# Hybrid decoder step: cached scores of the middle attention group by GpSimd and VectorE in place of TensorE, and a buffer of its own for the normalised retention rows

### What does this kernel compute?

```python
for g, (w, d) in enumerate(A_GROUPS):
    nk = w // d + 1
    dist = jnp.arange(nk) * d
    idx = buf_lens[g] + t0 + jnp.arange(qb)[:, None] - dist[None, :]
    kg = jnp.take(ext_k[g], idx, axis=1)
    vg = jnp.take(ext_v[g], idx, axis=1)
    s = jnp.einsum('bqhd,bqkhd->bhqk', qblk[:, :, g], kg) * scale - slopes * dist
    ...
# merged over the groups by softmax(lse)
# retention: rotary(q), rotary(k); o_r is normalised per head, times gn_g
```

### Which lines change?

The four middle tiles are no longer transposed and scored on TensorE in the retention heads; only the near tile is. In each attention head SyncE also loads the middle group's cached keys, GpSimd multiplies sixteen pieces of 128x1024 in place of eight, and adds the halves of ten of the products, so that VectorE sums 128x512 of those ten and 128x1024 of the other six. TensorE turns two more copies of the queries, and ScalarE copies them out. The last two sums of a head are done at the start of the next head. The normalised retention rows have their own buffer (`ro`), and GpSimd's rotation of the next head no longer waits for their transposes. Copies of one cache (`SPLIT_B`) go from the attention heads to the later stages.

```diff
+        ro = sb("ro", [P, TT, RV], F32, scope_b)
...
+            def middle_keys(h):
+                sp.wait_ge(far_summed, h * FAR_PIECES + 12)
+                settle(sp)
+                src = caches[1].rearrange("b (n m j) c h e -> j (b n) m c (h e)", n=4, j=4)
+                for j in range(4):
+                    sp.dma_start(far[j:P:4, 0:FAR_M, :], src[j, :, :, 0, bass.ds(h * DH, DH)]).then_inc(middle_in, 16)
             def far_keys(h, half):
-                if half == 0:
-                    sp.wait_ge(far_summed, h * FAR_PIECES + FAR_PIECES)
-                    settle(sp)
+                sp.wait_ge(far_summed, h * FAR_PIECES + (FAR_PIECES + 8 * half))
+                settle(sp)
                 src = caches[2].rearrange("b (n m q) c h e -> q (b n) m c (h e)", q=16, n=2)
-                for q in range(half * FAR_Q, (half + 1) * FAR_Q):
-                    sp.dma_start(far[q:P:DEC_T, :, :], src[q, :, :, 0, bass.ds(h * DH, DH)])\
-                        .then_inc(far_in, 16)
+                m = slice(half * FAR_M, (half + 1) * FAR_M)
+                for q in range(DEC_T):
+                    sp.dma_start(far[q:P:DEC_T, FAR_M:, :], src[q, :, m, 0, bass.ds(h * DH, DH)])\
+                        .then_inc(far_in[half], 16)
...
+            def cached_keys(h):
+                def summed(n):
+                    pool.wait_ge(far_summed, h * FAR_PIECES + (FAR_PIECES + n))
+                def product(out, of, n, halve=True):
+                    i = tt(out, far[:, of:of + FAR_PIECE, :], qrow[:, n:n + 1, :].to_broadcast([P, FAR_PIECE, DH]), ALU.mult)
+                    if halve:
+                        own.after(i)
+                        i = tt(out[:, :, 0:DH // 2], out[:, :, 0:DH // 2], out[:, :, DH // 2:DH], ALU.add)
+                    i.then_inc(far_prod, 1)
+                def middle(k):
+                    m = k * FAR_PIECE
+                    if k:
+                        summed((0, 1, 3, 9)[k])
+                    product(prod[:, :, :], m, 0, k > 0)
+                    product(far[:, m:m + FAR_PIECE, :], m, 1, k > 0)
+                def distant(side):
+                    pool.wait_ge(far_in[side], h * 128 + 128)
+                    for m in range(FAR_M, 2 * FAR_M, FAR_PIECE):
+                        product(far[:, m:m + FAR_PIECE, :], m, 2, side == 0)
                 pool.wait_ge(unit_free, h * A_UNITS + (3 + 10))
                 store_kv(h, 0)
+                pool.wait_ge(far_row, h * 2 + 1)
+                pool.wait_ge(middle_in, h * 64 + 64)
+                middle(0)
+                middle(1)
+                pool.wait_ge(far_row, h * 2 + 2)
+                distant(0)
+                middle(2)
                 pool.wait_ge(unit_free, h * A_UNITS + (3 + 23))
                 store_kv(h, 1)
+                middle(3)
+                distant(1)
+                summed(FAR_PIECES)
                 settle(pool)
+                for e in range(2):
+                    dst = fscr[0, bass.ds(h, 1), 4 * e:4 * e + 4, :].rearrange("h j (x m) -> x j (h m)", m=FAR_M)
+                    pool.dma_start(dst, fsum[:, 0, e * FAR_M:(e + 1) * FAR_M]).then_inc(far_out, 16)
+                dst = fscr[1, bass.ds(h, 1)].rearrange("h q (x m) -> x q (h m)", m=64)
+                pool.dma_start(dst, fsum[:, 1, :]).then_inc(far_out, 16)
+            with pool.Fori(0, H) as h:
+                own.enter(h, 10)
+                cached_keys(h)
+            own.leave(H)
...
-                pool.wait_ge(rt_done, r * 18 + 18)
                 rotation(r + 1)
...
+                    if u == 11:
+                        pe.wait_ge(unit_free, h * A_UNITS + (3 + 11))
+                        pe.wait_ge(o_read, h * QBLK + 1)
+                        for e in range(2):
+                            last = turn(bank[2][:, (2 + e) * P:(3 + e) * P], qdup[:, e, :])
+                        last.then_inc(far_turned, 1)
...
-            def transpose_tile(r, x, j):
-                if j == 0:
-                    pe.wait_ge(key_in, r * 64 + (32 * x + 32))
-                    settle(pe)
-                if j == 2:
-                    pe.wait_ge(unit_free, r * B_UNITS + (3 + U_B + 5 + 4 * x))
-                if j > 2:
-                    pe.wait_ge(key_copied, r * (2 * KTILES) + (KTILES * x + j - 2))
+            def turn_keys(r, x):
+                pe.wait_ge(key_in, r * 32 + (16 * x + 16))
+                settle(pe)
                 for h in range(H):
-                    last = turn(bank[KEY_BANK[j]][:, h * P:(h + 1) * P], keyslot[:, j, h * DH:(h + 1) * DH])
+                    last = turn(bank[2][:, h * P:(h + 1) * P], keyslot[:, h * DH:(h + 1) * DH])
                 last.then_inc(tg_done, 1)
...
-                    def score_tile(j):
-                        pe.wait_ge(key_copied, r * (2 * KTILES) + (KTILES * x + j + 1))
-                        g, variant = (0, 0) if j == 0 else (1, G + j - 1)
-                        for h in range(H):
-                            o = variant * TURNED + h * DEC_T
-                            last = pe.matmul(bank[4][quad(h), g * P:(g + 1) * P], qm[:, o:o + DEC_T],
-                                             keyt[j % KEYT][:, h * P:(h + 1) * P], start=(j < 2), stop=(j in (0, KTILES - 1)))
-                        last.then_inc(key_used, 1)
-                    for j in range(2, 4):
-                        transpose_tile(r, x, j)
+                    pe.wait_ge(key_copied, r * 2 + (x + 1))
                     pe.wait_ge(qm_done, r * 2 + (x + 1))
                     settle(pe)
-                    score_tile(0)
-                    score_tile(1)
-                    transpose_tile(r, x, 4)
-                    for j in range(2, KTILES):
-                        score_tile(j)
+                    for h in range(H):
+                        last = pe.matmul(bank[4][quad(h), 0:P], qm[:, h * DEC_T:(h + 1) * DEC_T],
+                                         keyt[:, h * P:(h + 1) * P], start=True, stop=True)
+                    last.then_inc(key_used, 1)
...
+                act.wait_ge(far_summed, h * FAR_PIECES + FAR_PIECES)
+                act.wait_ge(far_turned, h * 2 + 1)
+                act.activation(qrow[:, 0:2, :], bank[2][:, 2 * P:].rearrange("p (n e) -> p n e", e=DH), ACT.Copy)\
+                    .then_inc(far_row, 1)
...
+                act.wait_ge(far_turned, h * 2 + 2)
+                act.activation(qrow[:, 2, :], bank[2][:, P:2 * P], ACT.Copy).then_inc(far_row, 1)
...
+                def far_sum(n, h=h):
+                    dve.wait_ge(far_prod, h * FAR_PIECES + (n + 1))
+                    if n == 0 and not first:
+                        dve.wait_ge(far_out, h * 48)
+                        settle(dve)
+                    x = n // 8 * 4 + n % 4
+                    if n // 4 % 2 == 0:
+                        k, e = x // 2, x % 2
+                        src = far[:, k * FAR_PIECE:(k + 1) * FAR_PIECE, :] if e else prod[:, :, :]
+                        out = fsum[:, 0, e * FAR_M + k * FAR_PIECE:][:, 0:FAR_PIECE]
+                    else:
+                        m = FAR_M + x % 4 * FAR_PIECE
+                        src = far[:, m:m + FAR_PIECE, :]
+                        out = fsum[:, 1, x * FAR_PIECE:(x + 1) * FAR_PIECE]
+                    if 2 <= n < 12:
+                        src = src[:, :, 0:DH // 2]
+                    dve.tensor_reduce(out, src, AX.X, ALU.add).then_inc(far_summed, 1)
...
+                        if j == 0 and t in (0, 2) and not first:
+                            far_sum(14 + t // 2, h - 1)
...
+                rows(2, SPLIT_B, f * SPLIT_ROWS, SPLIT_ROWS)
...
+                    rows(2, SPLIT_B, KT_N * SPLIT_ROWS + 512 * (n - 2), 512)
```

More of the change, by code:

```diff
@@ L66 @@
 B_UNITS = 10
-A_TG, B_TG = 12, 10
+A_TG, B_TG = 12, 2
 U_B = H * A_UNITS
@@ L71 @@
 A_COPY_B = 5
-D_COPY_B = A_COPY_B - 2
 QUAD = P // H
 TURNED = H * DEC_T
-KTILES, TILES = 5, 13
-KEYT = 3
+TILES = 13
 VTILES = TILES + 1
 OWN = G * DEC_T
-OWN_AT, FAR_AT = 2 * P, 2 * P + OWN
-COLS = FAR_AT + P
-Q_VARIANTS = G + 4
+OWN_AT, FAR_AT = P, P + OWN
+COLS = FAR_AT + 2 * P
 SLOTS = ((0, 5), (5, 9), (9, 13))
-KEY_BANK = (2, 3, 0, 2, 3)
-FAR_Q = DEC_T // 2
+FAR_M = 32
+SPLIT_B, SPLIT_ROWS = A_COPY_B - 2, 127
 FAR_PIECE = 8
-FAR_PIECES = 64 // FAR_PIECE
+FAR_PIECES = 2 * 64 // FAR_PIECE
 ND_W = (384, 384, 256, 256)
@@ L124, in shape_constants @@
             for h in range(H):
-                to = far[h, q] if g == 2 else near[h, q, g]
-                to[:] = np.where(dist <= w, -slope[g, h] * dist, MASKED)
+                old[h, q, g] = np.where(dist <= w, -slope[g, h] * dist, MASKED)
                 own[h, q, g] = np.where(ok, -slope[g, h] * new, MASKED)
-    bias[:, :DEC_T, 0:OWN_AT] = near.reshape(H, DEC_T, OWN_AT)
+    bias[:, :DEC_T, 0:OWN_AT] = old[:, :, 0]
+    bias[:, :DEC_T, FAR_AT:] = old[:, :, 1:].reshape(H, DEC_T, 2 * P)
     bias[:, :DEC_T, OWN_AT:FAR_AT] = own.reshape(H, DEC_T, OWN)
@@ L249, in bass_hybrid_step @@
```

(135 more changed lines are left out.)

55 lines of the change are left out of this document (17 added, 38 removed).

### Where does the old version spend its time?

How to read it: one execution, slowest core, us unless ns; L and a number is a source line. 1 busy time by engine, 2 the same in 40 slices (tenths; PEclk the granted TensorE clock), 3 DMA queues, 4 the chain that set the end, 5 groups by cost and what they waited for, 6 DMA issues and landing times.

```text
span 859.9 us, 20014 instructions
## 1 busy us (share of the span) xinstructions
PE 838.1 (97%) x7644; PEld 804.0 (93%) x7644; DVE 445.5 (52%) x799; ACT 248.3 (29%) x370; POOL 206.6 (24%) x181
## 2 busy tenths in 40 slices
PE   7999999999999999999999999999999999999996
PEld 6999999999999999998889798898899999999996
DVE  4347834595438644683545444455473333333467
ACT  4123421441224403243232223312252222222200
POOL 0019201650138002923414205125100000000003
PEclk9999999999999999999999999999999999999999
DMA  7998979776995899676789597596958877777713
GB/s 235 214 252 316 328 197 234 281 273 220 200 364 170 280 197 275 227 270 238 269 321 333 201 390 270 205 387 213 415 171 292 276 241 257 269 264 271 258 50 111
DMA packets 162730, 220.02 MB, mean 256 GB/s; under 512 B 8576, under 2 KB 136320, under 8 KB 160960
## 3 DMA queue, kind: packets, MB, share of 16 engines
q1 hardware_dynamic: 157856, 206.05, 76.2%
q0 software_dynamic: 4176, 11.02, 3.9%
q10 hardware_dynamic: 656, 2.36, 0.7%
HBM read 206.68 MB, written 100.01 MB: 357 GB/s over the span
## 4 chain that ended last, share of the span: by engine, by line
PE 88%; DVE 3%; SPq 3%; DMA 2%; issue 2%; ACT 1%; POOL 1%; POOLq 0%; DVEq 0%; ACTq 0%
PE bank L769 22%; PE bank L771 21%; PE bank L770 21%; PE bank L764 6%; PE bank L799 5%; PE bank L1076 3%; PE bank L894 2%; PE bank L869 2%; SPq L413 2%; DMA raw<-in_w_in_dram 1%; PE bank L1128 1%; DMA xn<-in_x_prompt_dram 1%; SPq L453 1%; PE bank L1153 1%; PE bank L1029 1%
## 5 line engine op out<-in xcount | busy, mean ns | idle before, releaser
L769 PE MATMUL bank<-xh,wh 128*128 128x288 f32 x640 | 192.5, 301 | 0.6 <-DVE vn L1558 0.6
L771 PE MATMUL bank<-xh,wl 128*128 128x288 f32 x640 | 189.0, 295 | 0.0
L770 PE MATMUL bank<-xl,wh 128*128 128x288 f32 x640 | 188.9, 295 | 0.0
L769 PE MATMUL bank<-wh,xh 128*128 128x256 f32 x640 | 184.1, 288 | 0.6 <-DVE wl L1491 0.3
L771 PE MATMUL bank<-wh,xl 128*128 128x256 f32 x640 | 179.3, 280 | 0.0
L770 PE MATMUL bank<-wl,xh 128*128 128x256 f32 x640 | 179.3, 280 | 0.0
L1491 DVE TENSOR_TENSOR wl<-raw,wh 128x1024 fp32r<-128x1024 f32 (+1 forms) x104 | 129.8, 1286 | 11.7 <-ACT wh L1291 11.0
L769 PEld LDWEIGHTS bank<-wh,xh 128*128 128x128 f32 x640 | 121.3, 190 | 3.9 <-issue 2.5
L1291 ACT ACTIVATE wh<-raw 128x1024 fp32r<-128x1024 f32 (+1 forms) x104 | 101.7, 1018 | 78.1 <-PE bank L799 43.7
L769 PEld LDWEIGHTS bank<-xh,wh 128*128 128x128 f32 x640 | 120.9, 189 | 1.7 <-issue 1.2
L770 PEld LDWEIGHTS bank<-wl,xh 128*128 128x128 f32 x640 | 121.4, 190 | 0.2
(11 more groups left out here) (206 smaller groups left out, 1449.2 us busy)
## 6 DMA issues: line engine op xcount, KB each, us to landing
raw<-in_w_in_dram SPq DMA_DIRECT2D x128, 256.0 KB
out_dram<-in_cache_kv_w_dram SPq DMA_DIRECT2D x16, 2040.0 KB, 10.1
out_dram<-in_cache_kv_w_dram SPq DMA_DIRECT2D x32, 1020.0 KB, 9.6
cslot<-in_cache_kv_w_dram SPq DMA_DIRECT2D x24, 1024.0 KB, 8.7
far<-in_cache_kv_w_dram SPq DMA_DIRECT2D x32, 512.0 KB, 10.3
out_dram<-in_cache_kv_w_dram SPq DMA_DIRECT2D x20, 504.0 KB, 10.7
raw<-in_w_in_dram SPq DMA_DIRECT2D x16, 512.0 KB
keyslot<-in_cache_kv_w_dram SPq DMA_DIRECT2D x8, 1024.0 KB, 8.1
```

Source lines behind the costliest of these rows:

```text
L769: pe.matmul(out, lhs[0](k), rhs[0](k), start=(k == 0), stop=False)
L770: pe.matmul(out, lhs[0](k), rhs[1](k), start=False, stop=False)
L771: last = pe.matmul(out, lhs[1](k), rhs[0](k), start=False, stop=(k == n - 1))
```

### How long did it take before?

| what | value |
|---|---|
| median of 3 runs | 861.21 us (859.97 to 863.41) |
| the profiled execution, its own time | 861.55 us |
| its span in the trace | 859.9 us |
| granted TensorE clock, mean | 0.998 of full speed |
| busy: PE, DVE, ACT, POOL | 838.1, 445.5, 248.3, 206.6 us |
| start of one attention head's products on GpSimd to the next head's | 92.5 us |
| DMA, mean over the span | 256 GB/s |

### What happened to the run time?

The edit saved 0.72% of the run time.

The kernel after takes 854.74 us, the median of 4 runs (852.75 to 856.63), beside 861.05 us before, now the median of 4 runs too (859.97 to 863.41): a ratio of 0.9928, 95% interval 0.9915 to 0.9941. It is faster by 6.3 us, where 26 were forecast.

What follows compares the result with a forecast made beforehand. TensorE was taken to bound the kernel, busy for 838.1 of 859.9 us. The forecast took off 30 us, added 1 us for the new transposes and 3 us for new waits: 835 us, between 827 and 848.

Steps and rivals of the forecast that it cites:

- What TensorE saves: Key tiles and scores in the retention heads: some 4.0 us go with the wait, 3.4 without; 27 to 32 us over eight sequences.
- GpSimd's work: Attention heads: sixteen products 42.5 us and ten half sums 13.3 us, about 56 us a head against 92.5 us between heads.
- The slow low halves: VectorE's low halves beside GpSimd's products: two more pairs a head may lose 2.5 us each, mostly hidden by TensorE's lead.
- 3 us for new waits: Term of the sum: 3 us added for new waits, as TensorE runs some units ahead and should hide most slowing.
- 1 us for the new transposes of queries: TensorE's eight new transposes of queries were put at about 1 us in all.
- The separate buffer only keeps the rotation from becoming a new wait: GpSimd's rotation in the retention heads: the separate buffer only prevents a new wait; the sum gives it no time.
- The strongest way to lose: VectorE waits for late products, evictions and TensorE stop; 9 us a head gives about 868 us; chance of slower 0.05.

### Why was the prediction wrong?

Forecast were 835 us, between 827 and 848; measured were 854.74 us. The direction held, the size did not. **The main cause: TensorE's stretches with key tiles and scores became 27.6 us shorter, as forecast, but 20.9 us came back, nearly all as waits and lower clock elsewhere, where the forecast allowed 4 us.** GpSimd's new work gave back most of it, 5.5 us in attention heads 2 to 4 and 6.9 us at the hand-over to the retention heads. The rest are waits that the old work had covered: loads of cached values issued too late for a faster TensorE gave back 6.4 us, and the stretches in which GpSimd's rotation is awaited 1.9 us. With GpSimd's products cut to two columns, the last sums cut and the values loaded earlier, the kernel took 838.13 us: 15.5 of the 18.9 us at the first three places were regained.

- **What TensorE saves** was forecast as 27 to 32 us, from one sequence's 4.9 us of key transposes, scores and a wait, of which about a fifth stays. It measured 27.6 us over eight sequences. This term was right, at the low end; the sum took 30 us. 2.7 us of it is not work gone but the second sequences' remaining transposes, moved to a place where TensorE had waited.
- **GpSimd's work** was forecast as 56 us a head. Products took 126.1 + 38.2 us and half sums some 62 us, over four heads 56.5 us each. The size was right; the conclusion was not. It was held against 92.5 us between heads, as if only the total counted. GpSimd cannot begin before the queries are turned: in the last head the products begin at 333.7 us, 35 us after the head's start, and with stores and waits between them run to 399.1 us, 6 us past the head's end at 392.9. In the first three heads that tail lies under the next head. Behind the last there is only the point where the engines meet, and no term of the sum stood for it. GpSimd came there at about 402.5 us, and TensorE stood still until 404.1. Cutting the last four products and sums of that head alone brought the hand-over from 22.7 to 17.0 us and the kernel to 847.43 us.
- **The slow low halves.** It was forecast that two more pairs a head may lose 2.5 us each, and that TensorE, some units ahead, hides most of it. The pairs took 5.55, 4.72 and 6.11 us in the third head, and the low halves of the four heads 91.1 us in place of 65.7. TensorE's lead did hide most of it: the three pairs took 9.3 us more than at 2.35 us each, and about 1.5 us of the third head's growth came from behind them. But not all: the eviction of the queries stands behind the first slow pair, and each later head grew by 1.6 to 2.2 us, the new transposes' 0.24 us included. With the products cut to two columns the low halves took 54.1 us and the heads 92.6. The Trainium skill, page "SBUF — State Buffer", section "SBUF: two separate sides", says that a VectorE operation with two SBUF inputs and a GpSimd operation that reads SBUF shut each other out of a shared port. The trace of the kernel after agrees: the low halves, with two such inputs, were stretched, while VectorE's sums of 128x1024, with one, took 1.21 us beside GpSimd's products and without them.
- **3 us for new waits** was the step that failed, beside 1 us for the new transposes of queries, which was right (0.24 us a head). Together 4 us were forecast, and what came back measured 20.9 us. The lateness at the hand-over was missing from it, and so was a wait that the old work had covered: the loads of the second sequence's cached values stand behind a wait for stored states in SyncE's order. TensorE came 3.6 us sooner in each head and waited. With the values issued first the kernel took 849.36 us, and those stretches fell from 65.5 to 60.2 us.
- **The separate buffer only keeps the rotation from becoming a new wait** was right in the main; 2.2 us of waits for the rotation remain in the four retention heads. With the normalised rows put back into the rotated rows' buffer the kernel took 869.11 us, slower than before the change, so without this second part the change would have lost time.
- **The strongest way to lose**, VectorE held at the sums by late products, is not what the runs show for the heads. VectorE waited at the sums, 16.6 us in all, but in the third head TensorE's delays begin behind the slow low halves, and the costly lateness was at the end of the last head. No run cuts the lateness in the heads alone, so its share there is not shown.

What stays open: 4.6 us of the 27.6 are still missing with the products and last sums cut and the values loaded earlier (23.0 us gained on TensorE). TensorE's timeline has 1.3 us of them at the hand-over, 2.1 in the first sequences' stretches, where TensorE still waits 2.3 us for the rotation, 1.1 in the second ones and 0.9 in heads 2 to 4, less 0.7 that the first head gained; these were not tried one by one.

### What carries over to other kernels?

When work moves from the bounding engine to an idle one, busy time against the period is not enough: write down when it can start and when it ends, above all in the last turn before all engines meet, and what waits the removed work had been covering, loads in program order among them. The price of GpSimd products beside VectorE operations on two SBUF operands depends on where those operations stand in VectorE's order and on what waits behind them, and it can change with the sequence of GpSimd's instructions: here one such operation took 3.4 us beside one string of products and 13.2 us beside another. So look each of them up in the trace after a change.

### What did the runs show of the hardware?

- A string of GpSimd products can hold one VectorE subtraction of two SBUF tiles for the whole string: with the half sums left out, one took 13.18 us in each of four heads, where it takes 1.2 us alone, while the six products (14.0 us) kept their 2.3 to 2.4 us each. It need not: in the kernel before, inside an unbroken string of eight products, the slower subtraction took 3.4 us in each of four heads, and the products beside it 3.35 to 3.40 us. What decides between the two is not shown. With a half sum after each product, which waits for the product's end, a pair took 4.7 to 6.1 us, and some products 3.37 us in place of 2.39. Leaving GpSimd's half sums out, and so 15 us of its work a head, cost 42 us, most of it behind that hold.
- Two waits of TensorE cost more than their length. It stood still for 3.7 us at the hand-over, and 1.2 us after it had begun again its granted clock fell to 0.50, which is 1.2 GHz, for some 3 us. After 3.2 us of waiting for the rotation, with the normalised rows put back into the rotated rows' buffer, it ran at 0.50 through the next unit, 5.32 us in place of 2.98. So that kernel lost 14.4 us with only 8.4 us of added waits for the rotation. The waits of 1.6 and 1.5 us at the cached values left the clock at 1.00.
